# The RWKV scan of a one-core layer kernel rebuilt: stacked 128-row operands, another way to the block inverse, four-corner products

### What is the reference?

```python
def rwkv7_scan(r, w, k, v, a, b, s0):
    def step(S, inp):
        rt, wt, kt, vt, at, bt = inp
        sa = jnp.einsum('bhvk,bhk->bhv', S, at)
        S = S * wt[:, :, None, :] + sa[..., None] * bt[:, :, None, :] + vt[..., None] * kt[:, :, None, :]
        return S, jnp.einsum('bhvk,bhk->bhv', S, rt)
    S, o = lax.scan(step, s0, ...)
    return o, S
...
    mean = jnp.mean(o_r, axis=-1, keepdims=True)
    var = jnp.mean(jnp.square(o_r - mean), axis=-1, keepdims=True)
    o_r = (o_r - mean) * lax.rsqrt(var + RWKV_GN_EPS) * ln_g + ln_b
```

### What does the change do?

The scan's three programs are written anew. Values and the results u lie stacked in one tensor of 128 rows (`vu2`), keys and rates likewise (`kb`, `up_a`, `up_r2`), so that the output and the state step are each one set of 128-row products. The inverse of the diagonal blocks is built as a whole with eye columns appended to the weights' partners (`low_eye`, `second`), then applied to z; the corrections below the diagonal become two products with a 128x128 block-diagonal tensor (`below`) and one with `below_eye`. The products go between feature rows and token rows, so the halves are swapped on alternate tiles nearly everywhere. Values, keys and rates are turned with `eye` over 64 rows, head by head. Half of the `uppers` of a chunk is made one iteration earlier. One ScalarE table set that holds both logarithm and exponential is loaded by hand at the start of the stage. Added lines are shown, without ScalarE's order and the fill of the constants; the removed ones stand in the listing above.

```diff
+        low_eye = room.take(FT, 2, CH)
+        n_low, sum2 = room.take(FT, CH), room.take(FT, CH)
+        up_a = room.take(2, FT, CH)
+        up_r2, vu2 = ([room.take(2, FT, CH) for _ in range(2)] for _ in range(2))
+        kb = room.take(2, FT, CH)
+        second = room.take(FT, 2, CH)
+        fourth, inv = room.take(FT, CH), room.take(FT, CH)
+        below, below_eye = room.take(FT, P), room.take(FT, CH)
+        zero_eye = room.take(2 * CH)
...
+        def new_half(a):
+            return q_half(1 - (a & 1))
+        def old_half(a):
+            return q_half(a & 1)
+        def slot(a, q):
+            return (a // 2) * 2 + q
+        def to_tokens(pe, b, at, n, lhsT, rhs, start=True, stop=True):
             for a in range(FT):
                 for q in range(2):
+                    c = at + (a // 2) * n
+                    mm = pe.matmul(bank[b + q][new_half(a), c:c + n], lhsT[q_half(q), a, :], rhs(a, q), start=start, stop=stop, skip_group_check=not (start and stop))
             return mm
+        def to_features(pe, b, at, n, lhsT, rhs):
             for a in range(FT):
                 for q in range(2):
+                    c = at + (a // 2) * n
+                    mm = pe.matmul(bank[b + (a & 1)][q_half(q), c:c + n], lhsT(a, q), rhs(a, q), start=True, stop=True)
             return mm
...
+        def tok(x):
+            return lambda a, q: x[new_half(a), slot(a, q)]
+        def feat(x):
+            return lambda a, q: x[q_half(q), a]
...
+        PA, PB, PC, PD = 0, 2, 4, 6
+        def turn_values(pe, c):
+            if c >= 2:
+                pe.wait_ge(S["r_ln_var"], c - 1)
+            for a in range(FT):
+                at = RIGHT + (a // 2) * CH
+                for q in range(2):
+                    r = q_half(q)
+                    pe.matmul(bank[PD + q][old_half(a), at:at + CH], chunk(B4, c)[r, a, :], eye[r, :], start=True, stop=True)
+        def lowers(pe, c):
+            to_tokens(pe, PD, LEFT, CH, chunk(H, c), lambda a, q: chunk(XN, c)[q_half(q), a, :]).then_inc(S["r_low_done"], 1)
+        def uppers(pe, c, e, b):
+            if e == 1:
+                if c in (0, 1, 3):
+                    pe.wait_ge(S[f"slot_ab{(c + 1) // 2}"], 32)
+                if c == 1:
+                    pe.wait_ge(S["r_up_r1"], 1)
+                if c >= 2:
+                    pe.wait_ge(S["r_st0"], c - 1)
+            elif c:
+                pe.wait_ge(S["r_below_eye"], c)
+            for j in range(FT // 2):
+                a = 2 * j + e
+                for q in range(2):
+                    r = q_half(q)
+                    ar = ar_of(c)[r, a, :, :]
+                    for x, half in ((B3, old_half(a)), (XN, new_half(a))):
+                        mm = pe.matmul(bank[b + q][half, j * P:(j + 1) * P].rearrange("p (x t) -> p x t", x=2), chunk(x, c)[r, a, :], ar, start=True, stop=True)
+            mm.then_inc(S[f"r_up{e}_done"], 1)
+        def a_of_b(a, q):
+            return up_a[new_half(a), a & 1, slot(a, q)]
+        def square_up(pe, c):
+            pe.wait_ge(S["r_t1"], c + 1)
+            pe.wait_ge(S["r_up_a0"], c + 1)
+            pe.wait_ge(S["r_up_a1"], c + 1)
+            to_features(pe, PB, LEFT, CH, tok(t1), a_of_b).then_inc(S["r_sq_up"], 1)
+        def square_low(pe, c):
+            pe.wait_ge(S["r_n_low"], c + 1)
+            pe.wait_ge(S["r_v_tok"], 2 * (c + 1))
+            if c == 0:
+                pe.wait_ge(S["r_filled"], 7)
+            to_features(pe, PD, LEFT, P, a_of_b, tok(low_eye.rearrange("p s x t -> p s (x t)"))).then_inc(S["r_sq_low"], 1)
+        def fourth_up(pe, c):
+            pe.wait_ge(S["r_up2"], c + 1)
+            pe.wait_ge(S["r_second"], c + 1)
+            to_tokens(pe, PD, LEFT, CH, t2, feat(up2)).then_inc(S["r_four_up"], 1)
+        def fourth_low(pe, c):
+            to_tokens(pe, PB, LEFT, P, up2, feat(second.rearrange("p a x t -> p a (x t)"))).then_inc(S["r_four_low"], 1)
+        def eighth_up(pe, c):
+            pe.wait_ge(S["r_fourth"], c + 1)
+            pe.wait_ge(S["r_t4"], c + 1)
+            to_features(pe, PD, LEFT, CH, tok(t1), tok(fourth)).then_inc(S["r_eight_up"], 1)
+        def three_sums(pe, c):
+            pe.wait_ge(S["r_fourth_eye"], c + 1)
+            pe.wait_ge(S["r_sum2"], c + 1)
+            pe.wait_ge(S["r_eighth_eye"], c + 1)
+            to_features(pe, PD, LEFT, CH, tok(fourth), tok(sum2)).then_inc(S["r_sum3_done"], 1)
+        def inverse(pe, c):
+            pe.wait_ge(S["r_sum3"], c + 1)
+            if c:
+                pe.wait_ge(S["r_oc"], c)
+            to_tokens(pe, PB, LEFT, CH, t2, feat(up2)).then_inc(S["r_inv_done"], 1)
+        def below_blocks(pe, c):
+            pe.wait_ge(S["r_inv"], c + 1)
+            pe.wait_ge(S["r_z"], c + 1)
+            to_features(pe, PC, LEFT, CH, tok(n_low), tok(inv)).then_inc(S["r_below_done"], 1)
+        def turn_k_and_b(pe, c):
+            for a in range(FT):
+                for x, half in ((B3, old_half(a)), (XN, new_half(a))):
+                    at = (a & 1) * 4 * CH + (a // 2) * CH
+                    for q in range(2):
+                        r = q_half(q)
...
+        def z_from_keys(pe, c):
+            if c:
+                pe.wait_ge(S["r_o"], c)
+            else:
+                pe.wait_ge(S["r_up_r0"], 1)
+            for a in range(FT):
+                for q in range(2):
+                    at = (a // 2) * CH
+                    mm = pe.matmul(bank[PC + q][new_half(a), at:at + CH], up_a[old_half(a), a & 1, slot(a, q)], vu2[c % 2][old_half(a), a & 1, slot(a, q)],
+                                   start=(a < 2), stop=False, skip_group_check=True)
+            mm.then_inc(S["r_z_begun"], 1)
+        def z_from_state(pe, c):
+            pe.wait_ge(S["r_z_begun"], c + 1)
+            if c == 0:
+                pe.wait_ge(S["r_start"], 1)
+            elif c == 1:
+                pe.wait_ge(S["r_st_zero"], 1)
+            else:
+                pe.wait_ge(S["r_st"], c)
+            to_tokens(pe, PC, LEFT, CH, chunk(H, c), feat(state_in(c)), start=False).then_inc(S["r_z_done"], 1)
+        def u_within_blocks(pe, c):
+            pe.wait_ge(S["r_z"], c + 1)
+            if c + 1 < K:
+                pe.wait_ge(S["r_up_r1"], c + 2)
+            else:
+                pe.wait_ge(S["r_kb"], K)
+            to_features(pe, PA, LEFT, CH, tok(inv), tok(z_s)).then_inc(S["r_u0_done"], 1)
+        def below_times(pe, c, b, x, done):
+            for a in range(FT):
+                at = (a // 2) * CH
+                mm = pe.matmul(bank[b + (a & 1)][:, at:at + CH], below[:, a, :], x[:, a, :], start=True, stop=True)
+            mm.then_inc(S[done], 1)
+        def first_below(pe, c):
+            pe.wait_ge(S["r_u0"], c + 1)
+            pe.wait_ge(S["r_below"], 2 * (c + 1))
+            if c == 2:
+                pe.wait_ge(S["r_state_turned"], 1)
+            below_times(pe, c, PB, u0_s, "r_p1_done")
+        def second_below(pe, c):
+            pe.wait_ge(S["r_p1"], c + 1)
+            below_times(pe, c, PA, z_s, "r_p2_done")
+        def u_whole(pe, c):
+            pe.wait_ge(S["r_y"], c + 1)
+            pe.wait_ge(S["r_below_eye"], c + 1)
+            if c + 1 < K:
+                pe.wait_ge(S["r_up_r0"], c + 2)
+            to_tokens(pe, PC, LEFT, CH, below_eye, feat(z_s)).then_inc(S["r_u_done"], 1)
+        def out_of_state(pe, c):
+            pe.wait_ge(S["r_u"], 2 * (c + 1))
+            for a in range(FT):
+                for q in range(2):
+                    r, at = q_half(q), (a // 2) * CH
+                    pe.matmul(bank[PC + (a & 1)][r, at:at + CH], state_in(c)[r, a, :], chunk(B2, c)[r, a, :], start=(a < 2), stop=False, skip_group_check=True)
+        def out_of_tokens(pe, c):
+            pe.wait_ge(S["r_up_r0"], c + 1)
+            pe.wait_ge(S["r_up_r1"], c + 1)
+            for a in range(FT):
+                for q in range(2):
+                    at = (a // 2) * CH
+                    mm = pe.matmul(bank[PC + (a & 1)][q_half(q), at:at + CH], vu2[c % 2][:, a & 1, slot(a, q), :], up_r2[c % 2][:, a & 1, slot(a, q), :],
+                                   start=False, stop=(a >= FT - 2), skip_group_check=True)
+            mm.then_inc(S["r_o_done"], 1)
+        def state_step(pe, c):
+            pe.wait_ge(S["r_kb"], c + 1)
+            pe.wait_ge(S["r_u"], 2 * (c + 1))
+            to_features(pe, PA, LEFT, CH, lambda a, q: kb[:, a & 1, slot(a, q), :], lambda a, q: vu2[c % 2][:, a & 1, slot(a, q), :]).then_inc(S["r_d_done"], 1)
...
+        def head_means(pe, c):
+            pe.wait_ge(S["r_o"], c + 1)
+            if c + 1 < K:
+                pe.wait_ge(S["r_sum2"], c + 2)
+            pe.matmul(bank[PB], head_ones[:, :], flat2(o_c), start=True, stop=True).then_inc(S["r_mean"], 1)
+        def var_bank(c):
+            return PD if c + 1 < K else PC
+        def head_variances(pe, c):
+            pe.wait_ge(S["r_o_sq"], c + 1)
```

(189 more changed lines are left out.)

251 lines of the change are left out of this document (40 added, 211 removed).

### Where does the old version spend its time?

One profiled execution on the slowest core, in us unless ns is written; L12 is line 12 of the kernel. 1 busy time (PEld: TensorE's weight loads), 2 busy tenths in 40 slices (PEclk: granted clock), 3 DMA queues, 4 the chain that ended last, 5 costly groups with the idle time before them and its releaser, 6 DMA issues. The chain is left out here.

```text
span 1504.8 us, 35829 instructions
## 1 busy us (share of the span) xinstructions
PE 1371.9 (91%) x16149; PEld 1130.0 (75%) x16149; DVE 643.9 (43%) x970; ACT 570.8 (38%) x801; POOL 154.8 (10%) x272
## 2 busy tenths in 40 slices
PE   6999999897999999799999889999897599999990
PEld 5999999887999899688888789998886233333330
DVE  6333333672566656444555465522334122222225
ACT  6455545322656666424353563424314000000002
POOL 2000000100200011000000000000000133333320
PEclk8999999998999999899999999999997699999996
DMA  5333332301323333300000424641214799999945
GB/s 181 85 85 85 91 92 71 93 2 50 90 83 87 86 86 102 112 4 11 5 4 5 150 78 126 199 128 43 98 43 151 282 397 398 374 390 391 347 172 186
DMA packets 168393, 205.54 MB, mean 137 GB/s; under 512 B 24628, under 2 KB 148210, under 8 KB 155698
## 3 DMA queue, kind: packets, MB, share of 16 engines
q1 hardware_dynamic: 150626, 185.68, 36.0%
q0 software_dynamic: 15248, 15.48, 3.1%
q10 hardware_dynamic: 2368, 2.10, 0.5%
HBM read 242.55 MB, written 27.23 MB: 179 GB/s over the span
## 5 line engine op out<-in xcount | busy, mean ns | idle before, releaser
L242 PE MATMUL ps<-rounded,w_hi 128*128 128x272 f32 (+1 forms) x1200 | 353.0, 294 | 12.4 <-PEq L73 7.1
L243 PE MATMUL ps<-rounded,w_hi 128*128 128x272 f32 (+1 forms) x1200 | 349.6, 291 | 0.0
L244 PE MATMUL ps<-rounded,w_lo 128*128 128x272 f32 (+1 forms) x1200 | 348.7, 291 | 0.0
L242 PEld LDWEIGHTS ps<-rounded,w_hi 128*128 128x128 f32 (+1 forms) x1200 | 227.8, 190 | 21.3 <-issue 17.1
L244 PEld LDWEIGHTS ps<-rounded,w_lo 128*128 128x128 f32 (+1 forms) x1200 | 227.7, 190 | 0.3
L243 PEld LDWEIGHTS ps<-rounded,w_hi 128*128 128x128 f32 (+1 forms) x1200 | 227.3, 189 | 0.6
L229 DVE TENSOR_TENSOR w_lo<-ring,w_hi 128x1024 fp32r<-128x1024 f32 (+1 forms) x75 | 90.8, 1214 | 177.7 <-ACT w_hi L224 177.7
L224 ACT CAST w_hi<-ring 128x1024 fp32r<-128x1024 f32 (+1 forms) x75 | 77.7, 1038 | 150.0 <-DMA ring<-in_w_in 149.9
L1565 PE MATMUL ps<-rounded,d_high 128*128 128x272 f32 x384 | 114.3, 298 | 3.5 <-DVE rounded L1485 2.6
L1566 PE MATMUL ps<-rounded,d_high 128*128 128x272 f32 x384 | 112.2, 292 | 0.0
L1567 PE MATMUL ps<-rounded,d_low 128*128 128x272 f32 x384 | 112.0, 292 | 0.0
(11 more groups left out here) (421 smaller groups left out, 2220.1 us busy)
## 6 DMA issues: line engine op xcount, KB each, us to landing
ring<-in_w_in SPq DMA_DIRECT2D x72, 512.0 KB, 3.9
arena<-in_expert_w_gate SPq DMA_DIRECT2D x32, 1024.0 KB, 8.1
arena<-in_expert_w_up SPq DMA_DIRECT2D x32, 1024.0 KB, 10.5
arena<-in_expert_w_down SPq DMA_DIRECT2D x32, 1024.0 KB, 10.8
arena<-in_w_out SPq DMA_DIRECT2D x8, 512.0 KB, 4.0
arena<-in_wk_x SPq DMA_DIRECT2D x8, 512.0 KB, 3.8
arena<-in_wv_x SPq DMA_DIRECT2D x8, 512.0 KB, 4.2
arena<-in_wq_x SPq DMA_DIRECT2D x8, 512.0 KB, 4.3
```

Of the source, the lines that this page charges most:

```text
L242: pe.matmul(out, w_hi[j][:, k, 0:m], xh, start=(k == 0), stop=False)
L243: pe.matmul(out, w_hi[j][:, k, 0:m], xl, start=False, stop=False)
L244: mm = pe.matmul(out, w_lo[j][:, k, 0:m], xh, start=False, stop=(k == FT - 1))
```

### How long did it take before?

| | |
|---|---|
| median of 3 runs | 1507.09 us |
| span of the profiled execution | 1504.8 us |
| PE busy | 1371.9 us (91%) |
| weight loads busy | 1130.0 us (75%) |
| VectorE busy | 643.9 us (43%) |
| ScalarE busy | 570.8 us (38%) |
| the scan in the trace, first to last `per_head` | 639.9 to 864.8 us |

### What was predicted before the run?

TensorE's own work was taken as the bound: some 17 us of calls plus 2 us and a little of waits made 19.3 us an iteration, 4.6 less, some 40 us over nearly nine iterations; 1467 us, range 1451 to 1486.

### Did it help?

The kernel now needs 1.3% less time.

The kernel after took 1487.38 us (median of 4 runs, 1486.71 to 1488.24), the kernel before 1506.87 us beside it: ratio 0.9874, 95% interval 0.9858 to 0.9890, 19.5 us faster. The profiled execution's span went from 1504.8 to 1485.2 us.

| stretch | before, us | after, us | change |
|---|---|---|---|
| start of the scan's stage (first turning of the state) | 632.6 | 633.3 | +0.7 |
| from there to the first subtraction | 43.2 | 39.6 | -3.6 |
| six iterations, first to seventh subtraction | 149.83 | 133.62 | -16.2 |
| last two iterations, to the ninth | 45.67 | 50.35 | +4.7 |
| from there to the first key projection | 57.0 | 52.5 | -4.5 |

A forecast was written before the change was run, and what follows sets the result against it.

The forecast's parts named there:

- The direction: Whole kernel: faster, because four-corner calls replace diagonal ones on TensorE; chance of faster by over 0.5% put at 0.93.
- The size: Scan: 4.6 us less an iteration, over nearly nine iterations some 40 us less.
- some 17 us: TensorE's work in an iteration after: 11 four-corner, 5 two-corner or column-half, 4 128-column and 4 full-array calls.
- 2 us and a little: Iteration after: waits between TensorE and VectorE kept at 2 us, slightly more for changes between 64-row and 128-row products.
- a full-array call: TensorE in an iteration: about 1 us each before; four of them after, about 4 us.
- the 23.96 that the sum started from: Length in us of a scan iteration before the change, read from the profile rows as 766.61 - 742.65.
- waits and hand-overs: Scan iteration before: 2 us of the 23.96 beyond some 22 us of TensorE calls.
- Start and end of the scan stay about as long: Ends of the scan's stage: about unchanged in length, so the gain comes from nearly nine iterations.
- The rest held: Dense stages behind the scan: start earlier by the whole gain, and nothing there waits for the scan's transfers.
- VectorE's longer list: VectorE in an iteration: about 24 operations, some 16 us, nearly as much as TensorE, so waits between them won't shrink.
- The strongest case for the other side: Scan iteration: shape changes drain TensorE, halves don't overlap, VectorE in series; 24.6 us, kernel 1513 us; slower: chance 0.03.

### Why was the prediction wrong?

**The direction, and what made it, were right.** The forecast was that calls through all four corners of the array at 0.46 us replace ones over a single diagonal at 0.93, so that TensorE, whose work bounds the scan, needs less time for an iteration. Counted from the start of each call to the start of the next, over six iterations and with the gaps inside the calls, fifteen diagonal calls took 15.0 of the 24.97 us before; after, five over two corners or column halves take 5.8 of the 22.27. In their place came two more four-corner calls (1.0 us), two more with 128 columns (1.8) and two more with the full array (3.8). That makes 2.7 us less an iteration, 16.2 in the six, and it is the main cause of the measured outcome. Of the 2.7 us, 1.0 is less waiting for instructions in the middle of calls (11.6 us in six iterations before, 5.5 after), with 354 matmuls an iteration instead of 418.

That the order of the corners sets the price of a call was tried: with the order of the products altered so that two corners work at a time, all else equal, the kernel took 1500.4 us, 13 more. This is what the order is worth in the kernel after, and not its share of the 19.5 us gained, since nine calls of the kernel before went through four corners too.

**The size was wrong: 40 us were forecast, 19.5 came.** The step that failed is the price of an iteration after the change, "some 17 us" of TensorE and "2 us and a little" of waits, 19.3 us in all. Six iterations measured 22.27 us in the mean, 2.7 less than before (24.97) where 4.6 were forecast. By kind of call, in the mean of the six iterations and with the gaps inside the calls:

| calls in an iteration after | forecast, us | measured, us |
|---|---|---|
| 11 through four corners | 5.1 | 6.7 |
| 4 with 128 columns | about 3.5 | 3.8 |
| 5 over two corners or column halves | 4.7 | 5.8 |
| 4 with the full array | about 4 | 6.0 |
| waits for other engines | 2 and a little | 0.2, within the rows above |
| together | 19.3 | 22.3 |

First, the term furthest off: a full-array call was put at about 1 us. The two products with the 128x128 block-diagonal tensor took 1.92 and 1.93 us. The two full-array calls of the kernel before, which stream 512 columns behind two loads each, took 1.06 us; in the new ones sixteen loads of 128 columns, 0.116 us each, stand against 64 columns. With 1.92 in the sum, 4.6 us less would have been 2.7. That this meets the measurement so closely is luck: the other calls took some 3 us more than forecast with their gaps (a four-corner call 0.46 to 0.62 us without), the 2 us of waits for other engines did not come, and an iteration before was 1 us longer than the 23.96 that the sum started from.

Second: TensorE's path was priced by its time in the array alone, and the rest of an iteration was called waits and hand-overs. What the traces show instead are gaps inside the calls, in which TensorE waits for its instructions: 0.9 us an iteration after the change. When the two products were cut back to their 64x64 blocks, saving 2.0 us of array time an iteration, the iteration lost only 0.41 us. The rest turned into such gaps (2.5 us an iteration), 127 weight loads apart or a multiple of it, each ending over two microseconds behind the start of a transfer of instructions. The kernel took 1483.2 us, 4.2 less, and most of that came from its last iteration. With these 64x64 products in place, turning keys and rates in 16 wide products instead of 32 narrow ones, fewer instructions but 8.1 us more busy time in 134, brought the kernel from 1483.2 to 1475.6 us (5 us less by the ratios to the kernel before, with overlapping intervals); leaving the turning out brought it to 1466.9 (13 us less by the ratios). So TensorE's array and its supply of instructions stand close together as limits of this scan. The trace of the kernel before already had such gaps, weight loads of two calls there:

```profile
750.03 0.77 PEld L1213 LDWEIGHTS ps<-scr 64*64 64x64 f32 x22 [0.69 <-issue]
...
761.94 0.74 PEld L1220 LDWEIGHTS ps<-arena 64*64 64x64 f32 x26 [0.60 <-issue]
```

Between the two lie 382 loads, three times 127 and one. In the four iterations from 727 to 825 us such gaps come to 7.0 us, 1.8 an iteration: nearly the whole of the 2 us that the prediction booked as waits and hand-overs before the change.

**"Start and end of the scan stay about as long" failed too.** The last two iterations took 50.35 us instead of 45.67, where the sum had some 9 us less. In the last one the granted clock fell to 0.50, the products with the block-diagonal tensor took 3.2 and 3.5 us, and TensorE waited 3.6 us for the low part of the first dense weight, which ScalarE and VectorE made late. With the low part made earlier, alone, the kernel took 1484.3 us; with the gaps filled by idle matmuls, alone, the clock stayed at 1.00, the last iteration fell from 28.83 to 23.82 us and the kernel took 1485.2 us. With the products cut back to 64x64, alone, it took 22.81 us. The kernel before, with dense steps woven between the corrections of its last chunk, kept the clock at 1.00 there. What makes the clock fall is not shown: with the 64x64 products TensorE was busy 1.04, 1.25, 0.69 and 0.00 us in the four stretches of 2.00 us from 830 to 838, less than ahead of the fall in the kernel after (0.97, then 1.68), and the clock was still at 1.00. Part of the loss came back elsewhere: the stretch ahead of the first chunk's end lost 3.6 us and the one behind the scan 4.5 us. The latter agrees with the two table loads of 1.28 us that stood between the last variance and the dense stage, and with a wait of 2.6 us there; this is read from the traces and was not tried alone.

**The rest held.** From the first key projection to the end the time changed by 0.7 us, and the dense and expert stages started earlier by the gain. VectorE's longer list did not bind: 16.6 us of an iteration of 22, and from 719.6 to 828.7 us TensorE waited for it 0.9 us. The strongest case for the other side (halves that don't overlap, VectorE in series) did not come about.

### What carries over to other kernels?

Price a stream of small matmuls three times: by the columns streamed, by the columns loaded as weights, and by the number of instructions; here the three stood so close that lowering one of them paid only down to the next (2.0 us of array time an iteration brought 0.41). Gaps in the middle of a call, at a fixed distance in instructions and behind transfers of instructions, were waits for instructions here and not hand-overs. Count a call's price from a call of the same loads and columns, not from one that fills the array in another way. When work is woven into the gaps of a recurrence, look at its last round on its own: with nothing left to weave, an idle TensorE costs the wait, and here it cost the clock as well.

### What did the hardware show that was not expected?

With the products below the diagonal as 64x64, TensorE's loads and matmuls come in stretches of 254 between possible gaps; in the middle of the scan two such stretches took 3.8 and 4.1 us (from 744.34 to 748.18 and from there to 752.25 us) with one transfer of 16 KB of instructions in each. With the 64x64 products an iteration of 21.86 us held 740 pairs of load and matmul, 29.5 ns a pair, while a four-corner call alone runs at 0.46 / 32 = 14.4 ns a pair. Calls that go over the two diagonals one after the other, eight products each, overlapped so far that the next one started after 0.6 to 0.7 us instead of 0.93. The same code of six iterations took 133.6 to 136.5 us in three kernels that differ only in the last iteration, and the difference stood in the waits for instructions. A load of 128 columns took 0.116 us at a granted clock of 1.00 and 3.49 / 16 = 0.218 us at 0.50.
